# The two-row modulation sums leave TensorE for VectorE and GpSimd

## The edit

The eight two-row chunks are no longer multiplied by TensorE. VectorE sums each for c as it does the others, but into 512 columns of `z` that are free until the last in chunk is written, and GpSimd sums the same chunk for the context vector into columns of the other token tile: for each of 16 blocks of rows and each half of 256 columns a scaling into a scratch and an addition, each waited for before the next. A ring cell that both engines read is loaded again only when both are done. TensorE adds up the partitions of both sums, in two rounds of four matmuls. The two-row chunks are now numbers 1, 3, 5 and 7 of each layer's twelve and not 4 to 7, and nearly all chunks get other slots. ScalarE's copies go; the last in chunk's evacuation waits for the turn of chunk 7. The diff, cut where it only renames indices or moves scratch columns:

```diff
@@ -109,22 +109,30 @@
 SLOTS = len(LAYER_PIECES)
 OUT_SLOT, GATE_SLOT = PIECES * N_IN, PIECES * N_IN + len(OUT_PIECES)
 
-ADA_SLOTS = ((4, 6, 7, 8), (10, 11, 12, 13), (15, 16, 17, 18), (20, 21, 23, 24), (30, 31, 32, 33), (35, 36, 37, 38), (40, 41, 42, 43), (45, 46, 47, 48),
-             (50, 52, 54, 56), (67, 68, 70, 71), (74, 75, 77, 78), (80, 81, 82, 83))
-ADA_TURN = (9, 14, 19, 28, 34, 39, 44, 49, 57, 72, 79, 84)
+ADA_SLOTS = ((4, 6, 8, 9), (5, 7, 10, 12), (13, 14, 16, 17), (18, 20, 22, 24), (21, 23, 25, 26), (29, 31, 37, 39), (38, 40, 41, 43), (42, 44, 45, 47),
+             (49, 50, 52, 54), (59, 61, 63, 65), (68, 70, 72, 73), (76, 78, 80, 82))
+ADA_TURN = (11, 15, 19, 28, 31, 41, 45, 49, 57, 67, 75, 84)
+ADA_BOTH = (1, 3, 5, 7)
+INDEX_SLOT, LAST_HEADS_SLOT, MIXED_SLOT = 21, 50, 55
+ADA_BY_INDEX, ADA_BY_HEADS, ADA_BY_MIXED = (sum(turn < slot for turn in ADA_TURN) for slot in (INDEX_SLOT, LAST_HEADS_SLOT, MIXED_SLOT))
+POOL_SETUP = 1
 ADA_LAYER = len(ADA_SLOTS)
 ADA_L = DEPTH * ADA_LAYER
 
 
 def ada_both(a):
 
-    return 4 <= a % ADA_LAYER < 8
+    return a % ADA_LAYER in ADA_BOTH
+
+
+def ada_like(a):
+
+    return [m for m in range(a) if ada_both(m) == ada_both(a)]
 
 
 def ada_chunk(a):
 
-    l, n = a // ADA_LAYER, a % ADA_LAYER
-    return 4 * l + n - 4 if ada_both(a) else 8 + 8 * l + (n if n < 4 else n - 4)
+    return len(ada_like(a)) if ada_both(a) else 2 * PIECES + len(ada_like(a))
 
 
 RAW, HIGH = 10, 6
...
@@ -158,23 +166,23 @@
 
     done = {}
     n_pe = n_dve = 0
+    n_pool = POOL_SETUP
     for l in range(DEPTH):
         for q in range(SLOTS):
             for p, blocks in parts_of(q):
                 for half in range(2):
                     if 2 * half in blocks:
                         n_pe += 1
-                        done[w_at[l, p, half][0]] = ("pe", n_pe)
+                        done[w_at[l, p, half][0]] = [("pe", n_pe)]
             for n, slots in enumerate(ADA_SLOTS):
                 for part, slot in enumerate(slots):
                     for half in range(2) if slot == q else ():
                         a = l * ADA_LAYER + n
+                        n_dve += 1
+                        done[a_at[a, part, half]] = [("dve", n_dve)]
                         if ada_both(a):
-                            n_pe += 1
-                            done[a_at[a, part, half]] = ("pe", n_pe)
-                        else:
-                            n_dve += 1
-                            done[a_at[a, part, half]] = ("dve", n_dve)
+                            n_pool += 8
+                            done[a_at[a, part, half]].append(("pool", n_pool))
     assert len(done) == len(halves)
     return halves, w_at, a_at, [done[i] for i in range(len(halves))], n_split
 
...
@@ -242,6 +256,8 @@
         W0 = KT * TOK
         wtail = wsmall[:, 0:256].rearrange("p (l k n) -> p l k n", l=DEPTH, k=KT)
         mod_rows = wsmall[:, 256:768]
+        both_rows = [z[:, s * ZW + 4096:s * ZW + 4608] for s in range(NT)]
+        scaled_rows = z[:, ZW + 6912:ZW + 7168]
         wgates = wsmall[:, 256:512].rearrange("p (k n) -> p k n", k=KT)
         zt = z[:, :].rearrange("p (t n) -> p t n", t=NT)
         part_rows = [wsmall[:, c0:c0 + P] for c0 in (0, 128, 512, 640)]
...
@@ -344,70 +360,69 @@
                 dve.wait_ge(half_high, key_split(m, j) + i + 1)
                 dve.tensor_tensor(ring_r[:, PAIR[b], half], ring[:, PAIR[b], half], high[:, PAIR[b], half], ALU.subtract).then_inc(half_low, 1)
 
-        def ada_pe(pe, a, j):
-
-            if a >= 1 and j == 0:
-                pe.wait_ge(ada_rows, a)
-                pe.wait_ge(ada_done, a)
+        def ada_pool(pool, a, j):
+
+            if j == 0 and ada_like(a):
+                pool.wait_ge(ada_turned, ada_like(a)[-1] + 1)
             for q in range(PIECE_KT):
                 i = A_AT[a, j, q // 2]
                 if q % 2 == 0:
-                    pe.wait_ge(raw_full[i % RAW // 2], 16 * (i // RAW + 1))
-                k = PIECE_KT * j + q
-                mm = pe.matmul(ps[32 * q:32 * q + 2, 7, :], cols[:, C_SILU + 2 * k:C_SILU + 2 * k + 2],
-                               pool_f[:, i % RAW, q % 2 * CHUNK:(q % 2 + 1) * CHUNK], start=(j == 0), stop=(j == 3), tile_position=(0, 32 * q))
-                if q % 2:
-                    mm.then_inc(half_done["pe"], 1)
+                    pool.wait_ge(raw_full[i % RAW // 2], 16 * (i // RAW + 1))
+                by = col(C_SILU + 2 * (PIECE_KT * j + q) + 1)
+                for part in range(2):
+                    w = pool_f[:, i % RAW, q % 2 * CHUNK + part * TOK:][:, 0:TOK]
+                    rows = both_rows[1][:, part * TOK:(part + 1) * TOK]
+                    first = j == 0 and q == 0
+                    chain(pool, "pool", pool.tensor_scalar(rows if first else scaled_rows, w, by, None, ALU.mult))
+                    if first:
+                        chain(pool, "pool", pool.memset(scaled_rows, 0.0))
+                    else:
+                        chain(pool, "pool", pool.tensor_tensor(rows, rows, scaled_rows, ALU.add))
 
         def ada_sum(dve, a, j):
 
-            if j == 0 and a >= 1:
-                dve.wait_ge(ada_turned, a)
+            rows = both_rows[0] if ada_both(a) else mod_rows
+            if j == 0 and ada_like(a):
+                dve.wait_ge(ada_turned, ada_like(a)[-1] + 1)
             for q in range(PIECE_KT):
                 i = A_AT[a, j, q // 2]
                 if q % 2 == 0:
                     dve.wait_ge(raw_full[i % RAW // 2], 16 * (i // RAW + 1))
                 w, by = pool_f[:, i % RAW, q % 2 * CHUNK:(q % 2 + 1) * CHUNK], col(C_SILU + 2 * (PIECE_KT * j + q))
                 if j == 0 and q == 0:
-                    s = dve.tensor_scalar(mod_rows, w, by, None, ALU.mult)
+                    s = dve.tensor_scalar(rows, w, by, None, ALU.mult)
                 else:
-                    s = dve.scalar_tensor_tensor(mod_rows, w, by, mod_rows, ALU.mult, ALU.add)
+                    s = dve.scalar_tensor_tensor(rows, w, by, rows, ALU.mult, ALU.add)
                 if q % 2 == 0:
                     chain(dve, "dve", s)
                 else:
                     s.then_inc(half_done["dve"], 1)
-                    dve.wait_ge(half_done["dve"], RING_DONE[i][1])
+                    dve.wait_ge(half_done["dve"], RING_DONE[i][0][1])
             if j == PIECES - 1:
                 dve.drain().then_inc(ada_rows, 1)
 
         def ada_turn(pe, a):
             pe.wait_ge(ada_rows, a + 1)
+            if ada_both(a):
+                pe.wait_ge(half_done["pool"], RING_DONE[A_AT[a, 3, 1]][1][1])
             if a >= 1:
                 pe.wait_ge(ada_done, a)
-            rows = mod_rows.rearrange("p (b g n) -> p g b n", b=4, g=GROUPS)
-            add = sel4[:, 0, :] if ada_both(a) else ones[:, 0:32]
-            for g in range(GROUPS):
-                mm = pe.matmul(ps[32 * g:32 * g + 32, 7, 0:P].rearrange("p (b n) -> p b n", b=4), add, rows[:, g], start=True, stop=True,
-                               tile_position=(0, 32 * g))
+            for m, sums in enumerate(both_rows if ada_both(a) else [mod_rows]):
+                rows = sums.rearrange("p (b g n) -> p g b n", b=4, g=GROUPS)
+                for g in range(GROUPS):
+                    mm = pe.matmul(ps[32 * g:32 * g + 32, 7, m * P:(m + 1) * P].rearrange("p (b n) -> p b n", b=4), ones[:, 0:32], rows[:, g],
+                                   start=True, stop=True, tile_position=(0, 32 * g))
             mm.then_inc(ada_turned, 1)
-
-        def ada_act(sc, a):
-            sc.wait_ge(half_done["pe"], RING_DONE[A_AT[a, 3, 1]][1])
-            if a >= 1:
-                sc.wait_ge(ada_turned, a)
-            for q in range(4):
-                c = sc.copy(mod_rows[32 * q:32 * q + 2, :], ps[32 * q:32 * q + 2, 7, :])
-            c.then_inc(ada_rows, 1)
 
         def ada_dve(dve, a):
             dve.wait_ge(ada_turned, a + 1)
             k = 4 * ada_chunk(a)
-            chain(dve, "dve", dve.transpose(turned[:, :], ps[:, 7, 0:P]))
             blocks = turned[:, :].rearrange("p (b n) -> p b n", b=4)
-            if ada_both(a):
-                c = dve.tensor_copy(adac[:, k:k + 4, :], blocks[:, :, 0:2])
-            else:
-                c = dve.tensor_copy(adac[:, k:k + 4, 0], blocks[:, :, 0])
+            for m in range(1 + ada_both(a)):
+                chain(dve, "dve", dve.transpose(turned[:, :], ps[:, 7, m * P:(m + 1) * P]))
+                c = dve.tensor_copy(adac[:, k:k + 4, m], blocks[:, :, 0])
+                if m < ada_both(a):
+                    chain(dve, "dve", c)
             c.then_inc(ada_done, 1)
 
 
...
@@ -995,11 +1010,18 @@
                         pool.wait_ge(x_square, l + 1)
                         if l >= 1:
                             pool.wait_ge(h_spilled, 16)
+                        both = [(slot, ADA_LAYER * l + n_, part) for n_ in ADA_BOTH for part, slot in enumerate(ADA_SLOTS[n_])]
+                        if l == 0:
```

(54 more changed lines are left out.)

## What the kernel has to compute

```python
sh1, sc1, gt1, sh2, sc2, gt2 = jnp.split((jax.nn.silu(c) @ w_ada + b_ada)[:, None, :], ADA_CHUNKS, axis=-1)
csh1, csc1, cgt1, csh2, csc2, cgt2 = jnp.split(jax.nn.silu(c_ctx) @ w_ada + b_ada, ADA_CHUNKS, axis=-1)
rq, rk, rv, rg, mq, mk, mv, mo, mg, gr, gm = _split_in(_modulate(x, norm1_g, sh1, sc1) @ w_in)
crq, crk, crv, crg, cmq, cmk, cmv, cmo, cmg, cgr, cgm = _split_in(_modulate(ctx, norm1_g, csh1, csc1) @ w_in)
```

## The kernel as it stood

| what | value |
|---|---|
| time, median of 3 runs | 1910.12 us (1908.91 to 1912.54) |
| profiled execution, time | 1902.08 us |
| its span, slowest core | 1900.2 us |
| TensorE busy | 1689.9 us, 89% |
| VectorE busy | 1125.4 us, 59% |
| ScalarE busy | 699.3 us, 37% |
| GpSimd busy | 114.6 us, 6% |
| TensorE, busy tenths in 40 slices of the span | 6999999999999999999999999999999956655444 |
| VectorE, the same | 5686676576667667667658677973246520055333 |
| granted clock of TensorE, tenths | 9999999999999999999999999999999976566655 |
| DMA share, tenths | 7966466766697796657677889768899999999997 |

### Its profile

One profiled execution on the slowest core, in us unless ns is written; L12 is line 12 of the kernel. 1 busy time (PEld: TensorE's weight loads), 2 busy tenths in 40 slices (PEclk: granted clock), 3 DMA queues, 4 the chain that ended last, 5 costly groups with the idle time before them and its releaser, 6 DMA issues.

```text
span 1900.2 us, 23808 instructions; the slowest of 8 cores (1894.4 to 1900.2 us)
## 1 busy us (share of the span) xinstructions
PE 1689.9 (89%) x9289; PEld 1195.7 (63%) x9289; DVE 1125.4 (59%) x2058; ACT 699.3 (37%) x1142; POOL 114.6 (6%) x141
## 2 busy tenths in 40 slices
PE   6999999999999999999999999999999956655444
PEld 5777777778877877777777887775785531121111
DVE  5686676576667667667658677973246520055333
ACT  5434445365344533453536544642232110011001
POOL 1000000000000000000000100000100010035220
PEclk9999999999999999999999999999999976566655
DMA  7966466766697796657677889768899999999997
GB/s 221 325 246 238 174 246 219 270 247 228 234 313 258 246 323 226 244 178 241 227 263 244 248 291 312 257 212 290 294 305 308 336 332 342 339 305 340 333 341 267
DMA packets 74400, 515.87 MB, mean 271 GB/s; under 512 B 8512, under 2 KB 8672, under 8 KB 14128
## 3 DMA queue, kind: packets, MB, share of 16 engines
q1 hardware_dynamic: 58976, 421.88, 64.1%
q0 software_dynamic: 15312, 92.46, 15.1%
HBM read 511.95 MB, written 2.36 MB: 271 GB/s over the span
## 4 chain that ended last, share of the span: by engine, by line
PE 73%; DMA 19%; DVE 5%; issue 2%; ACT 1%; POOL 0%; SPq 0%; POOLq 0%; ACTq 0%; DVEq 0%
PE ps L1392 16%; PE ps L1397 16%; PE ps L1393 15%; DMA pool<-in_stream_dram 10%; DMA pool<-in_up_dram,z 8%; PE ps L1489 3%; PE ps L1676 2%; PE ps L313 2%; PE ps L357 2%; PE ps L315 1%; PE ps L314 1%; PE ps L1134 1%; DVE wsmall L374 1%; PE ps L1272 1%; DVE pool_r L2364 1%
## 5 line engine op out<-in xcount | busy, mean ns | idle before, releaser
L2364 DVE TENSOR_TENSOR pool_r<-pool,pool_r 128x1024 fp32r<-128x1024 f32 x352 | 414.1, 1219 | 138.8 <-ACT pool_r L1875 135.9
L1875 ACT CAST pool_r<-pool 128x1024 fp32r<-128x1024 f32 x352 | 351.4, 1051 | 262.7 <-DMA pool<-in_stream_dram 240.1
L1392 PE MATMUL ps<-pool_r,h_r 128*128 128x512 f32 x1024 | 415.2, 406 | 6.1 <-ACT pool_r L1875 5.2
L1393 PE MATMUL ps<-pool_r,act_r 128*128 128x512 f32 x960 | 376.0, 392 | 0.0
L1397 PE MATMUL ps<-pool_r,h_r 128*128 128x512 f32 x1024 | 275.8, 391 | 2.3 <-DVE pool_r L2364 2.2
L1392 PEld LDWEIGHTS ps<-pool_r,h_r 128*128 128x128 f32 x1024 | 193.0, 189 | 84.0 <-issue 34.5
L1397 PEld LDWEIGHTS ps<-pool_r,h_r 128*128 128x128 f32 x1024 | 192.6, 188 | 44.8 <-DVE pool_r L2364 3.6
L1393 PEld LDWEIGHTS ps<-pool_r,act_r 128*128 128x128 f32 x960 | 181.1, 189 | 36.5 <-issue 0.7
L374 DVE SCALAR_TENSOR_TENSOR wsmall<-pool,cols,wsmall 128x512 f32<-128x512 f32 x240 | 180.1, 751 | 15.4 <-DMA pool<-in_stream_dram 8.5
L1489 PE MATMUL ps<-pool,z 128*32 128x512 f32 x632 | 106.1, 770 | 40.9 <-DMA pool<-in_stream_dram 37.9
L1393 PE MATMUL ps<-pool_r,z_r 128*128 128x512 f32 x352 | 139.3, 396 | 0.0
(11 more groups left out here) (534 smaller groups left out, 2351.9 us busy)
## 6 DMA issues: line engine op xcount, KB each, us to landing
pool<-in_stream_dram SPq DMA_DIRECT2D x373, 1024.0 KB, 7.7
z<-in_stream_dram SPq DMA_DIRECT2D x21, 1024.0 KB, 11.6
act<-in_stream_dram SPq DMA_DIRECT2D x6, 1024.0 KB, 14.0
r<-in_w_ple_dram POOLq DMA_DIRECT2D x8, 512.0 KB, 9.9
act<-in_w_uq_dram POOLq DMA_DIRECT2D x6, 576.0 KB, 9.8
act<-in_w_ukv_dram POOLq DMA_DIRECT2D x4, 768.0 KB, 11.7
act<-in_x_dram SPq DMA_DIRECT2D x4, 512.0 KB, 7.2
act<-in_x_dram POOLq DMA_DIRECT2D x4, 512.0 KB, 7.2
```

The lines of the kernel that those rows point to most:

```text
L1392: pe.matmul(ps[:, 2 * par + s, :], x_high, high_, start=(k == 0), stop=False)
L1393: pe.matmul(ps[:, 2 * par + s, :], x_low, high_, start=False, stop=False)
L1875: sc.copy(pool_r[:, RAW + w % HIGH, :], pool_f[:, i % RAW, :]).then_inc(half_high, 1)
L2364: dve.tensor_tensor(pool_r[:, i % RAW, :], pool_f[:, i % RAW, :], pool_r[:, RAW + w % HIGH, :], ALU.subtract).then_inc(half_low, 1)
```

## On the chip

Change in run time: +7.2%.

| | before | after |
|---|---|---|
| time, median | 1911.33 us | 2049.38 us |
| ratio, 95% interval | 1 | 1.0716 (1.0693 to 1.0739) |
| profiled execution, time | 1902.08 us | 2049.86 us |
| its span, slowest core | 1900.2 us | 2048.0 us |
| last in, out or gate product of the layers starts (slowest core) | 1254.5 us | 1402.3 us |

The kernel became 7.2% slower. All of it was lost in the two layers: from the last product of the layers to the end both executions take 645.7 us. In some executions the cores of one half of the chip ran at a lower clock and took longer, so the ratios with an interval leave these out, and of the kernel with half of GpSimd's sums, two of whose four executions took 2091 and 3316 us, the two that agree are used.

A forecast was written before the change was run, and what follows sets the result against it. TensorE was taken to set the pace from about 60 to 1330 us. About 30 us saved would give about 1880 us; TensorE's waits of 35 to 40 us for VectorE outweigh that: 1916 us, range 1873 to 1960.

The forecast's parts named there:

- TensorE's waits for VectorE: In dense slots 18 to 26 and 37 to 47 of both layers, TensorE waits for low halves of weights: 35 to 40 us.
- faster: Waits hidden in VectorE's idle time and the ring's lead, kernel takes 1881 us; faster by over 0.2% had chance 0.41.
- TensorE sets the pace at full clock and saves 30 us: From about 60 to 1330 us: 33.3 us of two-row products go, some 3 us of turning matmuls come, about 30 us saved.
- GpSimd needs 230 us, from a cast and an addition: GpSimd's 256 column halves, each a scaling of 0.25 us and an addition of 0.65 us: 230 us in all.
- GpSimd's time is hidden by itself: GpSimd's 230 us of sums for the two-row chunks add no time of their own to the layers.
- VectorE waits for the GpSimd operation in progress: VectorE's weight splits and sums in the layers: 60 to 75% of GpSimd's 230 us lands on them.
- VectorE's own loss: VectorE in the layers, from 982 us with its new sums to about 1130 to 1155 of 1240 us.
- the granted clock stays: TensorE from about 60 to 1330 us was at full granted clock; the forecast counted no change of it.
- the second program passes on what the layers lose: The second program follows the layers directly and passes on their saving of about 30 us: about 1880 us without other limits.

## Looking back

### Why the prediction had the right side and a small part of the loss

The forecast was slower with chance 0.52, 1916 us, with 1960 as the upper end; the kernel takes 2049.38 us, 138 us more than before and not 5. Three steps failed. GpSimd's work was put at 230 us and took 562. It was called hidden by itself, but it held cells of the weight ring, which cost about 50 us. TensorE's waits for VectorE were put at 35 to 40 us, and GpSimd beside VectorE cost 79 us and VectorE's new sums 22 more. The side was partly luck: it rested on those 35 to 40 us being a little more than the 30 us saved, and faster had a chance of 0.41.

**The main cause.** GpSimd and VectorE slow each other when both read SBUF, and VectorE had too little slack to take it. With GpSimd's sums left out the kernel took 1931.65 us; with GpSimd doing the same operations on a constant tile, with no ring cell held by it, it took 2011.07 us on the same chip. A ratio of 1.0454 to the kernel before remained even when TensorE never waited for GpSimd. VectorE was busy 1332.4 us with this work beside it and 1221.4 us without. In the changed kernel the splits of the weights, which read two operands in SBUF, took 1.39 us beside GpSimd's work and 1.22 us without it, while VectorE's evacuations, which read PSUM, took 0.74 and 0.75 us. No kernel was run in which GpSimd works without reading SBUF. What each part of the change brought, in us, the first three on the chip where the kernel before took 1927.03 us:

| part | us |
|---|---|
| TensorE's products and ScalarE's copies gone, new slots, second turning round | -17 |
| VectorE's new sums | +22 |
| GpSimd's operations beside VectorE | +79 |
| ring cells held until GpSimd is done | about +50 |

The parts were taken off in one order only, so each price holds with the ones above it in place. The 79 us contain what TensorE waited for GpSimd at the turning matmuls, 24.2 us in that kernel's trace. Without these waits, on another chip, the ratio was 1.0454 (1.0372 to 1.0536) against 1.0436 with them, so they cost little on balance.

**That TensorE sets the pace at full clock and saves 30 us.** With both engines' new sums cut, TensorE is busy 29.9 us less in the layers, so the saving itself was sized right, but it was idle 11 us more, and the kernel gained 17 us.

**That GpSimd needs 230 us, from a cast and an addition.** It needs 557 us (360.2 for the scalings and 197.0 for the additions) and 5 us of clearing. The addition was sized about right (0.65 us forecast, 0.72 alone, 0.82 in the kernel). The scaling was not: it was taken from a cast at 0.88 ns for each element, 0.25 us with a little overhead, but one of 256 elements with a factor from a column of SBUF takes 0.92 us with VectorE at rest, 3.6 ns for each element with its fixed cost in it, and 1.41 us on average. This is the term that was most mis-sized, by a factor of 5.6. With half of GpSimd's operations left out the kernel took 29 us more than with none of them, against about 133 us for all of them (reckoned from the ratio of 1.0716, for the same chip).

**That GpSimd's time is hidden by itself.** The forecast didn't count that GpSimd holds ring cells. Its operations for one piece come to 17.6 us (562 us over 32 pieces), while in the in projection a slot lasts 7.5 us (VectorE's evacuations of the third and of the last chunk, 44 slots apart, were at 107.5 and 437.6 us before). The ring has five pairs of cells and the loads go in order, so a pair held for over two slots takes the lead away: SyncE's loads waited 413.1 us for GpSimd, ScalarE's rounding 349.5 us for loads against 220.4 before, TensorE 50.2 us for ScalarE. Freeing the cells early took back about 50 us.

**That VectorE waits for the GpSimd operation in progress.** The conflict was seen rightly, from three tiny operations in the trace before, but in one direction only: GpSimd is held up as well, its scalings from 0.92 to 1.41 us. The Trainium skill, "SBUF — State Buffer", section "Who interferes with whom", says that "A DVE instruction with two SBUF inputs contends with a GpSimd instruction that reads SBUF"; DVE is VectorE. The trace agrees: the new sums, 751 ns without GpSimd, take 992 ns. VectorE's own loss was forecast at 138 to 173 us and measured at 111 us (with GpSimd on a constant), but this is near by luck: 60 to 75% of 230 us was assumed, and it was 20% of 562 us. (The sum of the forecast also starts too high: 982 and 138 make 1120 us and not 1130.) What failed is the step from there to TensorE: 35 to 40 us of waits were forecast from an average load of 91 to 93% and two dense stretches, and GpSimd beside VectorE alone cost 79 us. One reason, as far as the trace shows it, is that VectorE's load isn't even. The chain of waits of the changed kernel, in slots where a sum for c and a sum of a two-row chunk follow each other (start, duration, what):

```profile
356.47 2.80 DVE pool_r L2381 x2
359.27 0.89 DVE z L395
360.19 1.25 DVE z L395
361.47 0.86 DVE z L395
362.35 1.25 DVE z L395
```

Nothing but VectorE is on the chain in these 7 us, one split pair and four blocks of a new sum, and the attention's operations stand in the same queue behind them. A second reason is that TensorE waits for VectorE in three ways and only the low halves were in the forecast: where TensorE never waited for GpSimd, they made 33.2 us, the attention's softmax 30.3 us and an evacuation 6.7 us. How the 79 us divide between the two reasons isn't shown.

**That the granted clock stays.** It was taken as given. Two stretches of the layers after:

```profile
100.00:120.00 20.00, 13.71 (x50) 11.05 (x51) 14.71 (x24) 10.45 (x18) 11.86 (x10) 0.83 0.85 306
...
160.00:180.00 20.00, 20.00 (x102) 16.39 (x102) 15.45 (x35) 4.83 (x8) 0.00 (x0) 1.00 0.34 135
```

In the first, where TensorE is busy 13.7 of 20 us, the clock is 0.83, in the second, where it is busy throughout, 1.00. Of the two stretches between them one had 16.8 us of work at 1.00, the next 16.3 us at 0.83. Over the layers the clock was 0.95, single products that usually take 389 ns took up to 767, and TensorE was busy 25.0 us longer though 33.3 us of products had gone. So the waits seem to be paid for twice, as idle time and as a lower clock; no run changes the clock alone. Of this the Trainium skill, "TensorE: Matmul & The Clock Gate", section "Part 1: The HAM clock gate (the "warmup" mystery)", says that the default state is throttled and activity releases the throttle. The two rows agree with it; the stretch with 16.8 us of work had the full clock in spite of its gaps.

**That the second program passes on what the layers lose.** Right: 645.7 us from the last product of the layers to the end in both kernels.

### What to carry to other kernels

An engine that is 6% busy is not free: before work goes to GpSimd, take the time of exactly that operation with its operand kinds, and expect VectorE to lose time beside it wherever it reads two operands in SBUF (here 111 us for 562 us of GpSimd's work). Where a slow engine reads from a ring that a fast one streams through in order, compare its time for one piece with the length of a slot, not its total with the span. And VectorE, 75% busy in the layers with its new sums cut short (886 of 1176 us), beside a full TensorE had so little to spare that even 63 us of plain sums, with no GpSimd at work, cost 22 us.

### What the runs showed of the hardware that was not expected

- GpSimd's multiplication of 128 x 256 by a column of factors takes 0.92 us with VectorE at rest, more than its addition of two tensors of that size, 0.72 us. For each element that is four times its cast (3.6 against 0.88 ns), but the cast has 4096 elements and the multiplication 256, so fixed cost and rate aren't told apart.
- The slowing goes both ways and is uneven: GpSimd's scalings went from 0.92 to 1.53 us on average under VectorE, with single ones up to 3.11 us, while VectorE's splits went from 1.22 to 1.39 us beside GpSimd.
- VectorE's evacuations out of PSUM weren't slowed at all: 0.74 us for the 18 beside GpSimd's work, 0.75 us for the 10 others.
- The granted clock of TensorE went from 1.00 to 0.95 over the layers when it had 127 us of gaps, and its busy time from 1190 us to 1215 us with less work in it.
